# Where the softmax shares, copies and weight casts stand in the queues of a chunked attention layer

## The diff under test

Five things are rearranged, all in the attention stage; PE's queue is untouched.

1. `share(g)` takes the reciprocal of the two sums only, into two spare columns of `row`, waits for it, and a copy spreads the two columns to the 128 of `share_cols`.
2. `share(g)` stands ahead of the two `biased` of its round on DVE.
3. Before round 0, DVE's `keys_split(1)` stands ahead of `biased(0)` and `biased(1)`, and the weight split `U_K1B + 3` behind them.
4. In rounds 5 and 6, ACT's `copy_probs(2g+1)` and `keep_share(g)` stand ahead of the first weight cast.
5. `outputs_hi(6)` and `outputs_lo(6)` move from round 7 to the end of round 6 (`outputs_hi(6)` between two weight casts).

```diff
@@ ACT
                     copy_probs(2 * g)
-                    outputs_hi(g - 1)
                     if g + 1 < PAIRS:
+                        outputs_hi(g - 1)
                         exp(2 * g + 2)
-                        split(i)
                         copy_probs(2 * g + 1)
                         keep_share(g)
+                        split(i)
                         exp(2 * g + 3)
                         split(i + 1)
+                        if g == PAIRS - 2:
+                            outputs_hi(g)
                         split(i + 2)
@@ DVE
                 dve.wait_ge(exp_done, 2 * g + 2)
-                sums = row[:, 16 + 2 * g:18 + 2 * g].rearrange("p (a o) -> p a o", o=1)
-                dve.reciprocal(share_cols.rearrange("p (a n) -> p a n", a=2),
-                               sums.to_broadcast([P, 2, DH])).then_inc(share_ready, 1)
+                part = row[:, 32 + 2 * g:34 + 2 * g]
+                link(dve.reciprocal(part, row[:, 16 + 2 * g:18 + 2 * g]))
+                dve.tensor_copy(share_cols.rearrange("p (a n) -> p a n", a=2),
+                                part.rearrange("p (a o) -> p a o", o=1).to_broadcast([P, 2, DH])).then_inc(share_ready, 1)
...
             keys_in(1)
-            split(U_K1B + 3)
+            keys_split(1)
             biased(0)
             biased(1)
-            keys_split(1)
+            split(U_K1B + 3)
             keys_in(2)
             for g in range(PAIRS):
+                share(g)
                 for n in (2 * g + 2, 2 * g + 3):
                     if n < 2 * PAIRS:
                         if n >= 4:
                             dve.wait_ge(pt_done, n - 3)
                         biased(n)
-                share(g)
...
-                if g:
+                if 0 < g < PAIRS - 1:
                     outputs_lo(g - 1)
...
                 if PAIRS - 3 <= g < PAIRS - 1:
                     split(U_OUT1 + {5: 3, 6: 6}[g])
+                if g == PAIRS - 2:
+                    outputs_lo(g)
             outputs_lo(PAIRS - 1)
```

## The program it belongs to

```
layer 0: x = x + retention_pool_mixer(rms_norm(x, g0), ...);  x = x + squared_relu_mlp(rms_norm(x, g1), ...)
layer 1: x = x + chunk_attention(rms_norm(x, g2), ...);       x = x + squared_relu_mlp(rms_norm(x, g3), ...)
out = rms_norm(x, final_norm)

chunk_attention, for a chunk of 64 queries and a band of 576 keys, 16 heads of 64:
    s  = q_c @ k_b.T + bias[head]              (keys before the sequence masked)
    pr = softmax(s)
    o  = pr @ v_b ;  result = concat(o) @ w_out
```

## Where the time went without the edit

| | us |
|---|---|
| median of 3 runs | 967.17 |
| all three | 966.03, 967.17, 1048.0 |
| the profiled execution | 967.08 |
| its span, slowest core (4) | 965.3 |
| spans of the eight cores | 963.1 to 965.3 |
| PE busy in the span | 952.2 (99%) |
| DVE, ACT busy | 629.5 (65%), 470.0 (49%) |
| granted clock | 0.998 to 0.999 of full speed |

### Its profile

The page is one execution under the profiler, slowest core; times in us unless marked ns, Lnnn a source line. Parts: engine busy times, 40 slices in busy tenths (PEclk is TensorE's granted clock), DMA queues, the critical chain, the costliest instruction groups (busy, mean ns, idle before and its releaser), DMA issues.

```text
span 965.3 us, 14912 instructions; the slowest of 8 cores (963.1 to 965.3 us)
## 1 busy us (share of the span) xinstructions
PE 952.2 (99%) x6096; PEld 903.9 (94%) x6096; DVE 629.5 (65%) x891; ACT 470.0 (49%) x771; POOL 15.8 (2%) x33
## 2 busy tenths in 40 slices
PE   8999999999999999999999999999999999999997
PEld 7799999999999999999999999999988899978885
DVE  5775676766787536764476446756643366789886
ACT  5612233344467512671157313763333455579975
POOL 0000000010000000000000000000000010000000
PEclk9999999999999999999999999999999999999999
DMA  8521111142222420232113311232164164299994
GB/s 252 183 67 44 44 67 50 61 146 95 66 67 66 131 85 26 88 114 84 44 66 111 109 66 45 88 110 88 45 207 147 50 176 165 69 308 298 337 319 171
DMA packets 32516, 114.74 MB, mean 119 GB/s; under 512 B 3920, under 2 KB 5072, under 8 KB 32320
## 3 DMA queue, kind: packets, MB, share of 16 engines
q1 hardware_dynamic: 29808, 103.30, 33.2%
q0 software_dynamic: 2496, 10.47, 3.6%
q10 hardware_dynamic: 144, 0.02, 0.0%
HBM read 113.25 MB, written 0.52 MB: 118 GB/s over the span
## 4 chain that ended last, share of the span: by engine, by line
PE 89%; DVE 4%; DMA 3%; SPq 1%; ACT 1%; issue 1%; DVEq 0%; ACTq 0%
PE PS L513 42%; PE PS L683 20%; PE PS L526 15%; PE PS L801 4%; DMA spare<-weights 2%; PE PS L518 2%; DMA M<-x_in 1%; DVE more L1343 1%; PE PS L871 1%; DVE W_lo L1343 1%; PE PS L568 1%; SPq L460 1%; PE PS L858 1%; PE PS L843 0%; PE PS L595 0%
## 5 line engine op out<-in xcount | busy, mean ns | idle before, releaser
L995 ACT CAST W_hi<-raw 128x1024 fp32r<-128x1024 f32 x83 | 86.7, 1046 | 137.4 <-PE PS L513 109.6
L513 PE MATMUL PS<-A_hi,W_hi 128*128 128x320 f32 x640 | 146.0, 309 | 0.0
L513 PE MATMUL PS<-A_lo,W_hi 128*128 128x320 f32 x640 | 145.8, 309 | 0.0
L513 PE MATMUL PS<-A_hi,W_lo 128*128 128x320 f32 x640 | 145.7, 309 | 0.0
L1343 DVE TENSOR_TENSOR W_lo<-raw,W_hi 128x1024 fp32r<-128x1024 f32 x83 | 101.2, 1220 | 30.1 <-ACT W_hi L995 29.1
L513 PEld LDWEIGHTS PS<-A_lo,W_hi 128*128 128x128 f32 x640 | 107.1, 188 | 0.0
L513 PEld LDWEIGHTS PS<-A_hi,W_lo 128*128 128x128 f32 x640 | 107.0, 188 | 0.0
L513 PEld LDWEIGHTS PS<-A_hi,W_hi 128*128 128x128 f32 x640 | 106.9, 188 | 0.0
L1692 DVE TENSOR_TENSOR M<-PS,R 128x640 f32<-128x640 f32 x32 | 26.4, 825 | 97.2 <-PE PS L513 97.2
L683 PE MATMUL PS<-G_lo,W_hi 128*128 128x320 f32 x256 | 79.0, 309 | 0.0
L683 PE MATMUL PS<-G_hi,W_lo 128*128 128x320 f32 x256 | 78.9, 308 | 0.0
(11 more groups left out here) (296 smaller groups left out, 2012.8 us busy)
## 6 DMA issues: line engine op xcount, KB each, us to landing
raw<-weights SPq DMA_DIRECT2D x129, 512.0 KB, 3.6
X<-weights SPq DMA_DIRECT2D x24, 512.0 KB, 12.4
in_g<-weights SPq DMA_DIRECT2D x16, 512.0 KB, 12.0
spare<-weights SPq DMA_DIRECT2D x9, 512.0 KB, 12.2
M<-weights SPq DMA_DIRECT2D x9, 512.0 KB, 13.0
M<-bias_in POOLq DMA_DIRECT2D x13, 320.0 KB, 9.7
X<-x_in SPq DMA_DIRECT2D x8, 320.0 KB, 9.6
X<-x_in POOLq DMA_DIRECT2D x8, 320.0 KB, 9.2
```

The source lines that it names most:

```text
L513: last = pe.matmul(PS[:, pair_of(c) + half, 0:width], w[:, P * k:P * (k + 1)], x[:, k, first + width * half:first + width * (half + 1)], s ...
L995: act.copy(w_part(u, 0), landed_at(u)).then_inc(w_hi, 1)
```

## On the chip

The kernel needs nearly the same time, 0.18% less.

The change takes 965.29 us (median of 39 runs) against 967.06 of the kernel before (also 39). The ratio is 0.9982, with a 95% interval of 0.9977 to 0.9988: about 1.7 us faster, which is small but clear of the noise, and far within 2%. Nine of the 39 runs of the kernel before and four of the change's were in a slower state (987 us and more), which the ratio leaves out; the medians of the others are 966.85 and 965.22, 1.63 apart. A second measurement gave 963.77 against 965.75, ratio 0.9979 [0.9970, 0.9988], 2.0 us. The forecast was 965.7 with a range of 964.7 to 967.0, so it said 1.4 us and the runs say 1.6 to 2.0.

The account below looks back on a forecast made before the run. PE, busy 952.2 of 965.3 us, was taken as the bound. Attention's 0.61 at the start and 1.06 in rounds 6 and 7 make 1.67, of which 1.4 reaches the end: 967.08 to 965.7 us, range 964.7 to 967.0.

Parts of the forecast that it names:

- Keys ahead of `biased`: Ahead of round 0: K_lo ready at 783.1 instead of 786.95, so PE gets back 0.61 us, low bound 0.3.
- The reciprocal: DVE's share, eight times: two-column reciprocal 0.17 and spreading copy 0.25, so 0.46 us and not 0.95.
- Round 6: PE's turn_share(6) starts at 852.06, not 852.49, waiting for biased(15) instead of the reciprocal: gain 0.43 us.
- Round 7: Output tile gains 1.09 us, attend(7) 1.06; ACT's copy of head 14 becomes the new wait.
- ACT's copies: Round 6 on ACT: the cast of out+3 moving 0.2 either way against the copies, left in the range.
- The tail: Behind attention: core 4 keeps 1.4 us of 1.67 and stays slowest; the other cores move by 1.67.
- an earlier restart wins back lost transfer: Weight stream after its pause in core 4: 1.6 us of transfer lost there, so restarting earlier has something to win back.
- the stream sets the end: Tail of core 4: earlier restart brings no earlier landings, so it gains 0.61 alone, 966.5 us; chance 22%.
- the slower case: Tail of core 4: one more slow stretch of the stream, 1.6 lost against 0.61 gained, 968.1 us; chance 6%.
- A dear copy: DVE's share: the spreading copy takes near 0.95, attention gains 1.0, 966.2 us; chance 13%, shared with ACT's queue slipping.
- a slip of ACT's queue by 0.5: Rounds 6 and 7: ACT's queue slips 0.5, attention gains 1.0, 966.2 us; chance 13%, shared with the costly copy.
- The fourth: Attention and tail: no wait behind ACT and the tail follows fully, 2.66 less 0.2, 964.6 us; chance 12%.

Follow-up runs that it names:

- the one with all copies ahead: The change with ACT's copies of heads 14 and 15 also ahead of weight casts, and residual(0) ahead of out+9's low part: 963.94 us, ratio 0.9981.
- the keys alone: The kernel before with only keys_split(1) ahead of both biased: first scores of pair 0 to those of pair 1 took 8.27 to 8.28 us.
- the last experiment: The change with ACT's copies and shares of rounds 5 and 6 put back behind the first weight cast: 963.71 us, ratio 0.9978.
- the light kernels: Kernel before and change, each with half the bytes of the last 32 weight units: attend(7) to core's end 104.86 to 104.99 and 104.60 to 104.84 us.

## Review

### Why the prediction was right, and where it was off

**Keys ahead of `biased`: right in size.** The term was 0.61, and A moved by 0.61 in the change and alone. The added `biased` delay and the later weight split cost PE nothing.

**The reciprocal: right in kind.** The two groups of DVE in the change, against the one of 947 ns in the earlier trace rows:

```profile
L1770 DVE COPY M<-row 128x128 f32<-128x128 f32 x8 | 1.8, 227 | 0.3
L1769 DVE RECIPROCAL row<-row 128x2 f32<-128x2 f32 x8 | 1.2, 156 | 0.0
```

I had 0.17 and 0.25. The length was in the columns that are divided, not in the repeated reading. Against that stood the Trainium skill's advice to keep the number of chained DVE instructions low ("VectorE: DVE Perf Modes", Rules for kernel authors); here one became two, and DVE's time fell.

**Round 6: the term was mis-sized.** I took `biased(14)` as 0.44 later, counted from the first scores of round 5. It was 8.83 after them (850.00 in the earlier trace rows, round 5 begins at 841.17) and is 9.06 now (848.98 and 839.92), so 0.23 later. Two things make the difference: the share takes 0.34 from its start to that of `biased`,

```profile
848.64 0.16 DVE L1769 RECIPROCAL row<-row 128x2 f32<-128x2 f32 x1
848.83 0.23 DVE L1770 COPY M<-row 128x128 f32<-128x128 f32 x1
848.98 0.82 DVE L1757 CUSTOM_DVE_ANT_0 prob<-PS,X 128x640 f32<-128x640 f32 x1
```

and the low part of out+3 starts 0.12 earlier, which I had set to zero (7.58 behind the first scores of round 5 and not 7.70; it is 7.35 where the copies are put back). So round 6 gives 0.86 - 0.32 = 0.54, not 0.43.

**Round 7: right in kind.** PE has a new wait for ACT's copy of head 14: the transposes were due at 855.59 (854.12 and 1.47 behind, the distance in the kernel before) and start at 856.11, so 0.52, where I had put 0.58. The output tile has no wait. Since ACT's copy is what round 7 waits for, B ends by that copy and not by what PE gains in round 6. The copy is 0.22 earlier than forecast, through `biased(14)`. PE's transposes then start 0.14 behind its end, where I had 0.04, and the output tile follows `turn_share(7)` by 0.03, where I had 0.1. Together B gives 1.21, not 1.06; errors of both signs are in that.

**ACT's copies: no sign was given.** The prediction left the move of casts against copies in the range as 0.2 either way and gave it no term of its own. It costs 0.15 alone and 0.22 inside the change. It is a part of the change that works against it.

**The tail: right that it moves, wrong on which core counts, and the loss is not shown.** I forecast that 1.67 of attention would become 1.4 at the end, because the weight stream holds core 4, while the other cores would keep their pace. Attention gave 1.82. The times gave 1.6 to 1.8 in the first measurement and 2.0 in the second, with intervals of about 0.5 and 0.9 us either way. So neither the whole 1.82 nor a loss of 0.3 is excluded, and that 1.4 came near does not speak for the tail's term. In the first profile of the change the slowest cores are 1 and 0, five cores wait for late weights by 0.3 to 1.1 us, and core 4's C grew from 105.22 to 105.80. In the second profile no core waits, with the same kernel.

That the stream's restart follows PE is right, and stricter than I knew: it comes 11.9 us behind `attend(7)` in every kernel but the one with all copies ahead (12.6). That an earlier restart wins back lost transfer is not seen. From 3 to 8 us behind it the change's core 1 moves 252 GB/s where core 4 moved 228, but over the 80 us behind it the change's 319 stands against 317 before:

```profile
869.55:949.55 80.00, 80.00 (x366) 65.61 (x365) 70.07 (x68) 68.47 (x84) 0.00 (x0) 1.00 0.98 319
872.00:952.00 80.00, 80.00 (x366) 65.59 (x365) 70.59 (x68) 68.18 (x84) 0.00 (x0) 1.00 0.98 317
```

**What stays open.** Why PE waits for weights in five cores of the first profile of the change, and in one core or none in the others. Small waits of this kind came in the kernel before (0.17), with the keys alone on chip 1 (0.10 in core 3) and in the last experiment on chip 8 (0.19), so they belong to no one chip. That the landings hold the casts is shown by the light kernels; that they are also what reached PE in the first profile is what its rows say, and was not tested by a run, since the relief was tried only where PE had no such wait.

**The rivals.** That the stream sets the end (0.61 alone) is excluded by both measurements, and the slower case did not happen. A dear copy is excluded by its 227 ns, and a slip of ACT's queue by 0.5 by B. The fourth, no wait behind ACT, is excluded by the 0.52 in round 7.

### What to carry to other kernels

Before spreading a value over columns and then dividing, look at what the division costs per column: make it on the few distinct values and spread the results. When an engine's queue is full, an instruction that waits for another engine should not stand ahead of one that is ready, even if its result is wanted sooner; the copies of rounds 5 and 6, put forward, were a loss both alone and inside the change. And when several edits shorten the same wait, time them one by one: two of the five here give 1.71 of 1.82 us by PE's records.

### What the runs showed of the hardware

A reciprocal of 128 columns takes 947 ns and one of 2 columns 156, that is 6.3 ns a column, while a copy that reads two columns 64 times each takes 227. Stretches of PE's queue of 8 to 55 us repeat within 0.04 us over cores, executions and two chips (1 and 8), so that edits worth 0.1 us can be told in the records where the timed runs, with intervals of 0.5 to 0.9 us, can't tell them. The time of the kernel before differs by about 1.2 us between two measurements (967.06 and 965.75 to 965.90). With half the bytes of the last 32 units ACT's 7.3 to 9.2 us of waits for landings are gone in every core of the change on chip 8, and PE, which had no wait behind them there, is hardly faster: C is 104.60 to 104.84 against 104.61 to 104.98.
